# Five 32 KB half buffers and a first step for the expert weights, in place of four halves and a spare step

## The chip, the cores and the metric

The kernel runs as one program on one core of a Trainium2 chip. The metric is the device time of one execution in microseconds (us). All data are float32. A matrix multiplication runs on TensorE (PE), elementwise work on VectorE (DVE) and ScalarE (ACT), and GpSimd (POOL) and SyncE (SP) issue transfers. Sizes of transfers are given in MiB (128 partitions with 8 KB each are 1 MiB).

## The reference

A sequence of 256 tokens with 1,024 features goes through one mixing block and then through two decoder layers. Only the layers matter here:

```
for l in range(2):
    h = modulate(rms_norm(x)); p = h @ w_in[l]
    y = (retention(p), rwkv7_time_mix(p), short_conv(p))
    merged = sum(sigmoid(h @ w_gate[l,n] + b) * (y[n] @ w_branch[l,n]) for n in range(3))
    x = x + gate1 * (merged @ w_o[l])
    h2 = modulate(rms_norm(x))
    # hierarchical MoE: best group of 4, then 2 best of its 8 experts
    x = x + gate2 * sum_e weight_e * (silu(h2 @ w_gate_e) * (h2 @ w_up_e)) @ w_down_e
```

There are 32 experts for each layer. Each has a gate and an up matrix of 1024 x 512 and a down matrix of 512 x 1024, so the experts of one layer are 192 MiB of weights. All of them are read, whatever the router decides.

## The kernel before, in words

**The mixing part of a layer.** `layer_loads` is the queue of SP. It brings the 22 slabs of mixing weights (`mix_slabs_2`, 2 MiB each, the first one 1 MiB) through a ring of three slots of 16 KB for each partition. Slabs 0 to 10 are `w_in`, slabs 11 to 19 are two halves of `w_gate` and one `w_branch` for each of the three branches, and slabs 20 and 21 are the halves of `w_o`. Slab i is loaded once slab i-3 is used up (`left(i - SLOTS)`). PE uses them in this order in `merge`: gate products (L2121), branch products (L2134) and the output projection (L2159). After L2159 the router picks the experts, with a few dummy multiplications (`keep_busy`, L1533) meanwhile.

**The experts.** `experts` works in eight quads of four experts. Each quad has three groups of weights (gate, up, down), and each group consists of two halves of 32 KB for each partition (4 MiB). A half consists of four steps of 8 KB (1 MiB), each of 16 multiplications of 128 x 32 by 128 x 512 (L2484). Counted through a layer, the halves are m = 0 to 47, with m = 0, 1 the gate matrices of the first quad, 2, 3 the up and 4, 5 the down matrices.

**The buffers before.** `k.slots` holds two groups, which is four halves (128 KB). Its second slot lies partly under the ring: 48 of its 64 KB are the three ring slots, so six steps of the first group can be loaded only when the last three slabs have been used (`load_gates(1 + ...)`). `k.spare_slot` (8 KB) takes the first step of m = 4. Before the experts begin, 17 steps (17 MiB) are in place: the four halves m = 0 to 3 and that step.

**The order on SP before.** After slab 19 come waits for `y_done`, `ret_ready` and `conv_ready`, then 2 MiB of m = 0, the two halves m = 2 and 3, and the spare step, which together are 11 MiB. Slabs 20 and 21 (`w_o`) follow on the same queue. After each of slabs 19, 20 and 21 is used up, 2 MiB of m = 0 and 1 are loaded. Then the rest of m = 4 follows with the first step (`first_steps_used`) and the first half used up, and every later half as soon as the half in its place is used up (`halves_used`). The last half comes in three pieces. The first three slabs of the next layer follow when all but two halves are used.

**Other tables and rings.** The decay table of the retention (`decay_0` to `decay_3`, 512 KB) is part of `constants`, loaded once at the start. POOL issues 48 transfers of 1 MiB for the modulation weights (L441, `ada_ring`, three slots) in the first block.

Of the kernel before, what the change touches and what calls it, by code (L numbers as in the profile page):

```python
# [14 lines left out]
P = 128  # L15
# [51 lines left out]
RING_AT = int(124.25 * 1024)  # L67
# [5 lines left out]
def constants():  # L73
# [24 lines left out]
    rel = np.arange(S)[None, :] - i[:, None]  # L98
# [3 lines left out]
    out["iota"] = np.tile(np.arange(1, CAP + 1, dtype=np.float64), (P, 1))  # L102
    out["mod_8"] = (np.arange(P)[:, None] % ND == np.arange(ND)[None, :])
    out["by_8"] = (np.arange(P)[:, None] // ND == np.arange(-(P - P // ND), P)[None, :])
# [1101 lines left out]
def group_slot(k, g):  # L1206

    return k.slots[:, (g + 1) % 2, :]
# [4 lines left out]
BRANCHES = (1, 2, 0)  # L1213

# [152 lines left out]
def layer_loads(k, y, block):  # L1367
# [6 lines left out]
    def _(sp):  # L1374
# [19 lines left out]
        def load_half(g, part):  # L1394
            slot = group_slot(k, g)[:, part * GROUP // 2:(part + 1) * GROUP // 2]
            sp.dma_start(slot, expert_rows(io, l, g, part)).then_inc(sem.half_loaded[(g + 1) % 2][part][l], 16)

        def load_steps(g, part, first, count, loaded, back=0):

            at = part * GROUP // 2 + (first - back) * STEPS  # L1400
            sp.dma_start(group_slot(k, g)[:, at:at + count * STEPS], expert_rows(io, l, g, part, first, count)
                         ).then_inc(loaded, 16)

        def load_gates(i):

            load_steps(0, i // 2, i % 2 * 2, 2, sem.half_loaded[1][i // 2][l])
# [24 lines left out]
        for g in range(2, N_GROUPS):  # L1431
            if g == N_GROUPS - 3:
                rest_loads(k, y, sp)
            for part in range(2):
                if g == 2 and part == 0:
                    sp.wait_ge(sem.first_steps_used, past.first_steps_used + 1)
                    load_steps(g, part, 1, 1, sem.half_loaded[1][0][l], 1)
                    sp.wait_ge(sem.halves_used, past.halves_used + 1)
                    load_steps(g, part, 2, 2, sem.half_loaded[1][0][l], 1)
                    continue  # L1440
                sp.wait_ge(sem.halves_used, past.halves_used + 2 * (g - 2) + part + 1)
                if g == N_GROUPS - 1 and part == 1:
                    load_steps(g, part, 0, 2, sem.last_steps_loaded[0][l])
                    load_steps(g, part, 2, 1, sem.last_steps_loaded[1][l])
                    load_steps(g, part, 3, 1, sem.last_steps_loaded[2][l])
                else:
                    load_half(g, part)
# [107 lines left out]
def rwkv_inputs(k, y, block):  # L1555
# [11 lines left out]
    def _(pe):  # L1567
        y.products(pe, 6 * ND)
        pe.wait_ge(sem.lora_loaded, past.lora_loaded + 48)
# [424 lines left out]
def retention(k, y, block):  # L1994
# [55 lines left out]
    def _(dve):  # L2050
# [15 lines left out]
        at = k.columns["decay_0"][0]  # L2066
        decay = k.consts[:, at:at + R_H * S].rearrange("p (h s) -> p h s", h=R_H)
# [380 lines left out]
def experts(k, y, block):  # L2448
# [11 lines left out]
    def _(pe):  # L2460
# [11 lines left out]
        def loaded(g, part):  # L2472

            s = (g + 1) % 2
            more = 1 if s == 1 and part == 0 and g >= 2 else 0
            pe.wait_ge(sem.half_loaded[s][part][l], 16 * (g // 2 + 1 + s + more))

        def step_of_four(bank, left, half, at, j, last, back=0):

            rows = half[:, (j - back) * STEPS:(j - back + 1) * STEPS].rearrange("p (e c) -> p e c", e=QUAD)
# [6 lines left out]
        def four(bank, left, half, at, last):  # L2488
            for j in range(4):
                ins = step_of_four(bank, left, half, at, j, last)  # L2490
            return ins
# [21 lines left out]
        for q in range(N_QUAD):  # L2513
# [4 lines left out]
            halves = [[group_slot(k, 3 * q + n)[:, i * GROUP // 2:(i + 1) * GROUP // 2] for i in range(2)] for n in range(3)]  # L2518
            for half, ready in enumerate((sem.rows_left, sem.rows_right)):
                loaded(3 * q, half)  # L2520
                pe.wait_ge(ready, (past.rows_left, past.rows_right)[half] + q + 1)
                if q == 0 and half == 0:
                    for j in range(2):
                        step_of_four(0, rows[:, 0, :, :], halves[0][0], 0, j, False).then_inc(sem.first_steps_used, 1)
                    for j in range(2, 4):
                        ins = step_of_four(0, rows[:, 0, :, :], halves[0][0], 0, j, False)
                    ins.then_inc(sem.halves_used, 1)
                    continue
                four(0, rows[:, q % 2, :, :], halves[0][half], 4 * half, half == 1).then_inc(sem.halves_used, 1)
            for half in range(2):  # L2530
                loaded(3 * q + 1, half)
# [11 lines left out]
            if q == 0:  # L2543
                pe.wait_ge(sem.spare_loaded[l], 16)
                loaded(2, 0)
                for j in range(4):
                    half = k.spare_slot if j == 0 else group_slot(k, 2)
                    ins = step_of_four(1, gu_t, half[:, :], 0, j, True, 0 if j == 0 else 1)
                ins.then_inc(sem.halves_used, 1)
            else:  # L2550
                loaded(3 * q + 2, 0)
                four(1, gu_t, halves[2][0], 0, True).then_inc(sem.halves_used, 1)
            if q < N_QUAD - 1:
                loaded(3 * q + 2, 1)
# [3 lines left out]
            else:  # L2558
                pe.wait_ge(sem.last_steps_loaded[0][l], 16)
                for j in range(4):  # L2560
                    if j >= 2:
                        pe.wait_ge(sem.last_steps_loaded[j - 1][l], 16)
                    ins = step_of_four(0, gu_t, halves[2][1], 0, j, True)
# [83 lines left out]
def memory_map(k):  # L2647
# [36 lines left out]
    k.spare_slot = at("spare_slot", 36, [STEPS])  # L2684
# [15 lines left out]
    k.slots = at("expert_slots", 44.25, [2, GROUP])  # L2700

    k.squares = at("squares", 20, [2, NT, 512])
    k.square_sums, k.token_rstd = at("square_sums", 44, [2, NT]), at("token_rstd", 44 + 1 / 32, [NT])
    k.w_shift, k.spread_mod = at("w_shift", 36, [LAYERS, ND, N_G + N_E]), at("spread_mod", 40, [LAYERS, 2 * ND, ND])

    k.rest_wide = at("expert_weights_wide", 59.5, [N_E, S])
    k.rest_gate, k.rest_gu = at("gate_act", 93, [2, 2, S]), at("gate_up", 97, [2, 2, S])
# [167 lines left out]
```

## Time and profile before

| what | value |
|---|---|
| time, median of 3 runs | 2012.61 us (2012.33 to 2015.47) |
| span of the profiled execution, first to last instruction | 2009.9 us |
| TensorE busy | 1695.1 us (84%) |
| moved from HBM | 579.54 MB |
| mean over the span | 289 GB/s |
| mean granted TensorE clock | 0.920 |

The profile gives the span of the profiled execution; for what lies around the span there is only the difference to the timed runs, whose lowest is 2.4 us and whose median is 2.7 us above it. Its 40 slices are about 50 us each: the first block fills slices 1 to 6, then each layer has a stretch in which PE is nearly always busy and the transfers are light, and after it a stretch in which the DMA engines are always busy (slices 16 to 23 and 33 to 39).

### The profile page before, as it was taken

The page shows a single profiled execution, that of the slowest core. Times are in us where ns is not written, and L with a number is a line of the kernel's source. Part 1 is how long each engine was busy: PE and PEld are TensorE (multiplying, and loading weights), DVE is VectorE, ACT ScalarE, POOL GpSimd, SP SyncE. Part 2 cuts the span into 40 slices and gives each one's busy share as a digit, 9 for nine tenths or more (in the row PEclk, how much of TensorE's full clock was granted, in tenths as well). Part 3 has the DMA queues.
Part 4 walks back from the last instruction along what each step waited for, and adds up shares of the span by engine and source line. Part 5 has one row for each costly group of instructions (what it writes and reads, how often), then busy time and mean ns, then how long its engine had stood idle before and what let it go on. Part 6 is the DMA issues. An engine that isn't in the chain of part 4 may idle for free.

```text
span 2009.9 us, 26844 instructions
## 1 busy us (share of the span) xinstructions
PE 1695.1 (84%) x12123; PEld 1156.6 (58%) x12123; DVE 528.2 (26%) x975; ACT 319.6 (16%) x637; POOL 41.5 (2%) x79
## 2 busy tenths in 40 slices
PE   8998999999999996766666699999999866675666
PEld 6885877887888852212222188878888322221223
DVE  5786872633021120000000035231012100000002
ACT  2332313312211020000000042212011100000001
POOL 0010100100000000000000001000000000000000
PEclk9999999999999997778787899999999987778888
DMA  7798745203345779999999942133475899999996
GB/s 258 250 373 346 299 184 180 104 3 126 126 168 226 297 292 428 433 432 429 431 431 431 419 173 86 41 129 127 166 309 214 376 435 429 431 432 429 433 429 285
DMA packets 89735, 582.39 MB, mean 290 GB/s; under 512 B 12152, under 2 KB 14992, under 8 KB 69520
## 3 DMA queue, kind: packets, MB, share of 16 engines
q1 hardware_dynamic: 80464, 530.16, 64.7%
q0 software_dynamic: 6912, 50.33, 6.4%
q8 instruction: 99, 1.62, 0.3%
q10 hardware_dynamic: 2240, 0.11, 0.1%
q14 instruction: 20, 0.16, 0.0%
HBM read 579.54 MB, written 1.05 MB: 289 GB/s over the span
## 4 chain that ended last, share of the span: by engine, by line
PE 49%; DMA 33%; DVE 1%; issue 1%; ACT 1%
PE ps L1308 13%; DMA expert_slots<-in_w_exp_up 12%; DMA expert_slots<-in_w_exp_down 11%; DMA expert_slots<-in_w_exp_gate 10%; PE ps L2484 9%; PE ps L2121 8%; PE ps L2134 4%; PE ps L2159 3%; PE ps L1311 1%; PE ps L1789 1%; PE ps L2468 1%; PE ps L1801 1%; PE ps L1807 1%; PE ps L1759 1%; PE ps L1551 1%
## 5 line engine op out<-in xcount | busy, mean ns | idle before, releaser
L2484 PE MATMUL ps<-expert_slots,gathered 128*32 128x512 f32 x2048 | 322.6, 790 | 200.9 <-DMA expert_slots<-in_w_exp_up 111.8
L2484 PEld LDWEIGHTS ps<-expert_slots,gathered 128*32 128x32 f32 x2048 | 77.8, 139 | 435.8 <-issue 213.5
L1308 PE MATMUL ps<-h,ring 128*128 128x256 f32 x1216 | 275.5, 382 | 0.0
L1308 PEld LDWEIGHTS ps<-h,ring 128*128 128x128 f32 x1216 | 227.5, 190 | 37.0 <-issue 4.5
L2630 DVE TENSOR_TENSOR gate_up_rows<-silu_rows,ps 128x512 f32<-128x512 f32 x16 | 11.0, 688 | 749.8 <-issue 623.9
L2484 PE MATMUL ps<-expert_slots,gate_up_turned 128*32 128x512 f32 x1008 | 143.1, 719 | 75.6 <-DMA expert_slots<-in_w_exp_down 68.8
L2121 PE MATMUL ps<-h,ring 128*128 128x256 f32 x768 | 166.7, 379 | 0.0
L2121 PEld LDWEIGHTS ps<-h,ring 128*128 128x128 f32 x768 | 145.9, 190 | 19.8
L262 PE MATMUL ps<-u,ring 128*128 128x256 f32 x640 | 145.3, 382 | 0.0
L2484 PEld LDWEIGHTS ps<-expert_slots,gate_up_turned 128*32 128x32 f32 x1008 | 34.7, 128 | 172.9 <-issue 85.9
L262 PEld LDWEIGHTS ps<-u,ring 128*128 128x128 f32 x640 | 119.9, 190 | 20.4 <-issue 3.0
L316 DVE SCALAR_TENSOR_TENSOR ada_sum<-ada_ring,c_silu,ada_sum 128x1024 f32<-128x1024 f32 x84 | 107.8, 1283 | 15.0 <-DMA ada_ring<-in_w_ada 11.9
L2134 PE MATMUL ps<-y_branches,ring 128*128 128x256 f32 x384 | 83.9, 379 | 0.0
L2134 PEld LDWEIGHTS ps<-y_branches,ring 128*128 128x128 f32 x384 | 73.0, 190 | 9.9
L2575 ACT ACTIVATE gathered<-ps,row_mod 128x128 f32<-128x128 f32 x64 | 24.0, 456 | 305.2 <-PE ps L2468 305.2
L2468 PEld LDWEIGHTS ps<-pick,h_tok 128*128 128x128 f32 x512 | 58.4, 192 | 13.5 <-issue 13.5
L2468 PE MATMUL ps<-pick,h_tok 128*128 128x128 f32 x512 | 61.4, 278 | 0.0
L2504 PE MATMUL ps<-scatter,y_rows 128*128 128x256 f32 x256 | 60.0, 386 | 1.4 <-ACT y_rows L2601 1.4
L2504 PEld LDWEIGHTS ps<-scatter,y_rows 128*128 128x128 f32 x256 | 47.2, 190 | 22.6 <-issue 13.7
L2159 PE MATMUL ps<-merged,ring 128*128 128x256 f32 x256 | 58.6, 383 | 0.0
L1052 PE MATMUL ps<-mix,ring 128*128 128x256 f32 x256 | 57.2, 382 | 0.0
L2176 ACT ACTIVATE gates<-ps,layer_cols 128x256 f32<-128x256 f32 x48 | 22.7, 474 | 195.8 <-PE ps L2121 195.8
(468 smaller groups left out, 1635.8 us busy)
## 6 DMA issues: line engine op xcount, KB each, us to landing
expert_slots<-in_w_exp_up SPq DMA_DIRECT2D x32, 4096.0 KB, 33.3
expert_slots<-in_w_exp_down SPq DMA_DIRECT2D x28, 4096.0 KB, 33.7
expert_slots<-in_w_exp_gate SPq DMA_DIRECT2D x28, 4096.0 KB, 33.4
ring<-in_w_in SPq DMA_DIRECT2D x31, 2048.0 KB, 8.9
ada_ring<-in_w_ada POOLq DMA_DIRECT2D x48, 1024.0 KB, 7.5
ring<-in_w_gate SPq DMA_DIRECT2D x12, 2048.0 KB, 8.0
expert_slots<-in_w_exp_gate SPq DMA_DIRECT2D x8, 2048.0 KB, 8.6
ring<-in_w_branch SPq DMA_DIRECT2D x6, 2048.0 KB, 7.8
```

Of the source, the lines that this page charges most:

```text
L262: ins = nc.tensor.matmul(k.ps[0:w, t % 2, 0:S], slab[:, j, c:c + w], k.u_in[:, j, :], start=j == 0, stop=j == ND - 1)
L316: ins = nc.vector.scalar_tensor_tensor(acc, w, c, acc, ALU.mult, ALU.add)
L1052: ins = nc.tensor.matmul(k.ps[:, 3 + j // 2, j % 2 * S:(j % 2 + 1) * S], slab[:, m, j * P:(j + 1) * P], mix[:, 4 * row + m, :], start=Fals ...
L1308: ins = nc.tensor.matmul(k.ps[:, IN_BANK[t], 0:S], slab[:, j, c:c + w], k.h[:, j, :], start=j == 0, stop=j == ND - 1)
L2121: ins = nc.tensor.matmul(k.ps[:, t % 4, 0:S], slab[:, i, j % 4 * P:(j % 4 + 1) * P], k.h[:, i, :], start=i == 0, stop=i == ND - 1)
L2134: ins = nc.tensor.matmul(k.ps[:, 4 + t % 4, 0:S], slab[:, i, j * P:(j + 1) * P], k.y[:, BRANCHES[n], i, :], start=i == 0, stop=i == N_M - 1)
L2159: ins = nc.tensor.matmul(k.ps[:, j % 2, 0:S], slab[:, i, j % 4 * P:(j % 4 + 1) * P], merged[:, i, :], start=i == 0, stop=i == ND - 1)
L2176: nc.scalar.activation(gates[:, j, :], k.ps[:, t % 4, 0:S], ACT.Sigmoid, bias=cols["b_gate"][:, b:b + 1]).then_inc(sem.gate_stored, 1)
L2468: ins = nc.tensor.matmul(k.ps[:, 2 + b, j % 4 * P:(j % 4 + 1) * P], h2_tok[:, t, j, :], picks[:, q % 2, t, :], start=t == 0, stop=t == NT - 1)
L2484: ins = nc.tensor.matmul(k.ps[r, bank, :], left[:, at + j, r], rows[:, i, :], start=at + j == 0, stop=last and j == 3)
L2504: ins = nc.tensor.matmul(k.ps[:, 4 + j // 2, j % 2 * S:(j % 2 + 1) * S], y_rows[:, j, :], scatter[:, q % 2, :], start=q == 0 and j % 2 == ...
L2575: ins = nc.scalar.activation(rows[:, q % 2, j, :], k.ps[:, 3, j % 4 * P:(j % 4 + 1) * P], ACT.Identity, bias=shift[:, j:j + 1], scale=gain ...
```

## The change

The expert weights get one array of five halves (`k.halves`, 160 KB), which starts 8 KB lower than the slots did, and `k.first_step` (8 KB), which holds the first step of m = 0. So the first step of m = 5 can lie in the place of the first step of m = 0 from the start. The last 48 KB of the five halves are the ring: the last two steps of m = 3 and all of m = 4.

- The block behind slab 19 is now 1 MiB (first step of m = 5), 3 MiB (steps 1 to 3 of m = 0), the halves m = 1 and 2, and 2 MiB of m = 3, together 14 MiB, issued at the same place in the queue, ahead of slabs 20 and 21.
- After slab 19 is used up and the last `product_used`, the first step of m = 0 is loaded (1 MiB), and then after each of slabs 19, 20, 21 2 MiB of m = 3 and 4. So 21 steps (21 MiB) are in place.
- The rest of m = 5 (1 + 2 MiB) waits for the second step of the experts (`first_steps_used` + 2) and for the first half; m = 6 to 47 follow as before.
- The next layer's first three slabs wait for all but three halves.
- Room comes from the ring of descriptors of POOL's transfers (`dynamic_dma_scratch_size=1024`, 16384 without it), and from tables that now lie under the halves: `wa_lora`, `g_lora`, `rest_t`, and the decay table, which each layer loads anew (512 KB, behind the LoRA weights; PE and DVE wait for it with `lora_loaded` + 64). `squares` moves to other free room.

The diff, cut to its core:

```
-RING_AT = int(124.25 * 1024)
+N_HALVES = 5
+HALF = GROUP // 2
+HALVES_AT = 36.25
+RING_AT = int((HALVES_AT + 3 * 32 + 16) * 1024)
...
+def half_slot(k, m):
+    return k.halves[:, m % N_HALVES, :]
+
+def half_count(m):
+    s = m % N_HALVES
+    return 16 * (m // N_HALVES + 1 + (1 if s >= 3 or s == 0 and m >= N_HALVES else 0))
...
         for i in range(SLOTS):
             if l:
-                sp.wait_ge(sem.halves_used, past.halves_used - 2)
+                sp.wait_ge(sem.halves_used, past.halves_used - 3)
             load(i)
         for dst, src in (...
-                         (k.g_lora[:, :], io["rwkv_g_lora_2"][l])):
+                         (k.g_lora[:, :], io["rwkv_g_lora_2"][l]),
+                         (k.decay[:, :, :].rearrange("p h s -> p (h s)"), io["decay_constants"])):
             sp.dma_start(dst, src).then_inc(sem.lora_loaded, 16)
-        for i in range(SLOTS, N_MIX - 2):
+        for i in range(SLOTS, N_MIX):
             left(i - SLOTS)
             load(i)
-        sp.wait_ge(sem.y_done, past.y_done + NC)
-        sp.wait_ge(sem.ret_ready, past.ret_ready + 1)
-        sp.wait_ge(sem.conv_ready, past.conv_ready + 1)
-        load_gates(0)
-        for part in range(2):
-            load_half(1, part)
-        sp.dma_start(k.spare_slot[:, :], expert_rows(io, l, 2, 0, 0, 1)).then_inc(sem.spare_loaded[l], 16)
-        for i in range(N_MIX - 2, N_MIX):
-            left(i - SLOTS)
-            load(i)
-        for i in range(SLOTS):
-            left(N_MIX - SLOTS + i)
-            load_gates(1 + (N_MIX * (l + 1) + i) % SLOTS)
-        for g in range(2, N_GROUPS):
...
+            if i == FIRST_HALF_AFTER:
+                sp.wait_ge(sem.y_done, past.y_done + NC)
+                sp.wait_ge(sem.ret_ready, past.ret_ready + 1)
+                sp.wait_ge(sem.conv_ready, past.conv_ready + 1)
+                load_steps(N_HALVES, 0, 1, sem.first_steps_loaded)
+                load_steps(0, 1, 3, sem.half_loaded[0][l])
+                load_half(1)
+                load_half(2)
+                load_steps(3, 0, 2, sem.half_loaded[3][l])
+        for i in range(N_MIX - SLOTS, N_MIX):
+            left(i)
+            if i == N_MIX - SLOTS:
+                sp.wait_ge(sem.product_used, past.product_used + 3 * ND)
+                sp.dma_start(k.first_step[:, :], expert_rows(io, l, 0, 0, 0, 1)).then_inc(sem.first_steps_loaded, 16)
+            piece = 1 + (N_MIX * l + i) % SLOTS
+            load_steps(3 + piece // 2, piece % 2 * 2, 2, sem.half_loaded[3 + piece // 2][l])
+        sp.wait_ge(sem.first_steps_used, past.first_steps_used + 2)
+        load_steps(N_HALVES, 1, 1, sem.half_loaded[0][l])
+        sp.wait_ge(sem.halves_used, past.halves_used + 1)
+        load_steps(N_HALVES, 2, 2, sem.half_loaded[0][l])
+        for m in range(N_HALVES + 1, 2 * N_GROUPS):
+            if m == 2 * (N_GROUPS - 3):
                 rest_loads(k, y, sp)
...
+            sp.wait_ge(sem.halves_used, past.halves_used + m - N_HALVES + 1)
+            if m < 2 * N_GROUPS - 1:
+                load_half(m)
...
-    nc = bacc.Bacc("TRN2", target_bir_lowering=False, num_devices=1)
+    nc = bacc.Bacc("TRN2", target_bir_lowering=False, num_devices=1, dynamic_dma_scratch_size=1024)
```

## Rows read from the trace of the kernel before

**Rows 1.** The page, slices of 50 us: granted clock and DMA share in tenths.
```profile
PEclk9999999999999997778787899999999987778888
DMA  7798745203345779999999942133475899999996
```

**Rows 2.** The chain that ended last, by line, as shares of the span.
```profile
PE ps L1308 13%; DMA expert_slots<-in_w_exp_up 12%; DMA expert_slots<-in_w_exp_down 11%; DMA expert_slots<-in_w_exp_gate 10%; PE ps L2484 9%; PE ps L2121 8%; PE ps L2134 4%; PE ps L2159 3%; PE ps L1311 1%; PE ps L1789 1%; PE ps L2468 1%; PE ps L1801 1%; PE ps L1807 1%; PE ps L1759 1%; PE ps L1551 1%
```

**Rows 3.** The same chain in order of time: start, us, what.
```profile
783.53 6.65 PE ps L2484 x32
790.20 32.14 DMA expert_slots<-in_w_exp_gate
```

**Rows 4.** Windows: length, busy of PE, PEld, DVE, ACT, POOL; clock, DMA share, GB/s.
```profile
636.00:671.00 35.00, 35.00 (x164) 30.82 (x163) 3.65 (x9) 5.08 (x9) 0.00 (x0) 1.00 0.99 412
671.00:677.00 6.00, 6.00 (x29) 5.17 (x28) 2.74 (x7) 0.00 (x0) 0.00 (x0) 1.00 1.04 386
700.00:708.00 8.00, 8.00 (x45) 7.15 (x44) 0.97 (x2) 0.00 (x0) 0.00 (x0) 1.00 0.00 0
745.00:1139.00 394.00, 261.04 (x1649) 96.01 (x1644) 22.85 (x64) 22.84 (x46) 0.00 (x0) 0.81 1.00 431
```

**Rows 5.** Timeline of SP's queue, layer 0: start of the issue, us.
```profile
636.25 1.01 SPq L1396 DMA_DIRECT2D expert_slots<-in_w_exp_up  x2
637.30 0.54 SPq L1424 DMA_DIRECT2D spare_slot<-in_w_exp_down  x1
...
649.11 0.38 SPq L1379 DMA_DIRECT2D ring<-in_w_o  x1
...
662.92 4.92 SPq L1379 DMA_DIRECT2D ring<-in_w_o  x1
...
676.74 31.99 SPq L1401 DMA_DIRECT2D expert_slots<-in_w_exp_gate  x3
723.52 2.90 SPq L1401 DMA_DIRECT2D expert_slots<-in_w_exp_down  x2
```

**Rows 6.** DMA issues: us from issue to landing, the first two of layer 0, the last of layer 1.
```profile
spare_slot<-in_w_exp_down SPq DMA_DIRECT2D x1, 1024.0 KB, 33.7
...
ring<-in_w_o SPq DMA_DIRECT2D x1, 2048.0 KB, 27.3
...
ring<-in_w_o SPq DMA_DIRECT2D x1, 2048.0 KB, 27.4
```

**Rows 7.** Timeline of PE where `w_o` and the experts begin, layers 0 and 1.
```profile
662.73 13.98 PE L2134 MATMUL ps<-y_branches,ring 128*128 128x256 f32 x64
676.54 7.10 PE L2159 MATMUL ps<-merged,ring 128*128 128x256 f32 x32
...
722.39 13.94 PE L2484 MATMUL ps<-expert_slots,gathered 128*32 128x512 f32 x128
...
1515.56 7.14 PE L2159 MATMUL ps<-merged,ring 128*128 128x256 f32 x32
```

**Rows 8.** PE resuming after idle time (brackets), then the windows behind it.
```profile
1057.00 6.39 PE L2484 MATMUL ps<-expert_slots,gathered 128*32 128x512 f32 x32 [6.02 <-DMA expert_slots<-in_w_exp_gate]
...
1057.00:1062.00 5.00, 5.00 (x24) 1.18 (x28) 0.00 (x0) 0.00 (x0) 0.00 (x0) 0.50 1.01 429
1062.00:1063.00 1.00, 1.00 (x12) 0.20 (x4) 0.00 (x0) 0.00 (x0) 0.00 (x0) 0.70 1.07 459
1896.00:1898.00 2.00, 1.93 (x12) 0.59 (x16) 0.00 (x0) 0.00 (x0) 0.00 (x0) 0.50 0.99 426
1898.00:1899.00 1.00, 1.00 (x8) 0.20 (x4) 0.00 (x0) 0.00 (x0) 0.00 (x0) 0.57 1.06 459
```

**Rows 9.** POOL's transfers by tile: issue ns, and DVE's waits (us, times).
```profile
L441 POOL DMA_DIRECT2D ada_ring<-in_w_ada x48: 527/527/760, 44.8 to 267.7; - x48
...
  DMA ada_ring<-in_w_ada: 16.5, 15
```

**Rows 10.** Timeline of PE in the first us.
```profile
26.87 17.65 PE L262 MATMUL ps<-u,ring 128*128 128x256 f32 x80
```

More of the change, by code:

```diff
@@ L97, in constants, with decay_constants @@
     out["inv_freq"] = (np.float32(10000.0) ** (-(np.arange(64, dtype=np.float32)) / np.float32(64)))[i % 64][:, None]
-    rel = np.arange(S)[None, :] - i[:, None]
+    out["iota"] = np.tile(np.arange(1, CAP + 1, dtype=np.float64), (P, 1))
+    out["mod_8"] = (np.arange(P)[:, None] % ND == np.arange(ND)[None, :])
+    out["by_8"] = (np.arange(P)[:, None] // ND == np.arange(-(P - P // ND), P)[None, :])
+    return {k: np.asarray(v, np.float32) for k, v in out.items()}
+def decay_constants():
+    rel = np.arange(S)[None, :] - np.arange(P)[:, None]
+    out = {}
     for h in range(R_H):
@@ L1213 @@
 BRANCHES = (1, 2, 0)
+FIRST_HALF_AFTER = N_MIX - 3
 def in_slabs(k, l):
@@ L1392, in left @@
                 sp.wait_ge(sem.w_o_done, past.w_o_done + 4 * (i - N_IN - 9 + 1))
[L1394 to L1402, printed above, removed]
@@ L1431, in _ @@
-        for g in range(2, N_GROUPS):
-            if g == N_GROUPS - 3:
-                rest_loads(k, y, sp)
[L1434 to L1447, printed above, removed]
+            if i == FIRST_HALF_AFTER:
[7 more added lines that the diff above has]
+                load_steps(3, 0, 2, sem.half_loaded[3][l])
@@ L2470, in gather, with loaded, step_of_four @@
                 ins.then_inc(sem.gathered, 1)
[L2472 to L2481, printed above, removed]
+        def loaded(m):
+            pe.wait_ge(sem.half_loaded[m % N_HALVES][l], half_count(m))
+        def step_of_four(bank, left, rows, at, j, last):
+            rows = rows.rearrange("p (e c) -> p e c", e=QUAD)
             for i in range(QUAD):
@@ L2489, in four @@
             for j in range(4):
-                ins = step_of_four(bank, left, half, at, j, last)
+                ins = step_of_four(bank, left, half[:, j * STEPS:(j + 1) * STEPS], at, j, last)
             return ins
@@ L2517, in _ @@
                 pe.wait_ge(sem.y_rows_stored, past.y_rows_stored + 2 * q)
-            halves = [[group_slot(k, 3 * q + n)[:, i * GROUP // 2:(i + 1) * GROUP // 2] for i in range(2)] for n in range(3)]
+            halves = [[half_slot(k, 6 * q + 2 * n + i) for i in range(2)] for n in range(3)]
             for half, ready in enumerate((sem.rows_left, sem.rows_right)):
-                loaded(3 * q, half)
+                loaded(6 * q + half)
                 pe.wait_ge(ready, (past.rows_left, past.rows_right)[half] + q + 1)
                 if q == 0 and half == 0:
[L2523 to L2526, printed above, removed]
+                    pe.wait_ge(sem.first_steps_loaded, 32 * (l + 1))
+                    for j in range(4):
+                        weights = halves[0][0][:, j * STEPS:(j + 1) * STEPS] if j else k.first_step[:, :]
+                        ins = step_of_four(0, rows[:, 0, :, :], weights, 0, j, False)
+                        if j < 2:
+                            ins.then_inc(sem.first_steps_used, 1)
                     ins.then_inc(sem.halves_used, 1)
@@ L2530, in _ @@
             for half in range(2):
-                loaded(3 * q + 1, half)
+                loaded(6 * q + 2 + half)
                 four(1, rows[:, q % 2, :, :], halves[1][half], 4 * half, half == 1).then_inc(sem.halves_used, 1)
@@ L2542, in _ @@
             pe.wait_ge(sem.gu_t_ready, past.gu_t_ready + q + 1)
[L2543 to L2552, printed above, removed]
+            loaded(6 * q + 4)
+            four(1, gu_t, halves[2][0], 0, True).then_inc(sem.halves_used, 1)
             if q < N_QUAD - 1:
-                loaded(3 * q + 2, 1)
+                loaded(6 * q + 5)
                 four(0, gu_t, halves[2][1], 0, True).then_inc(sem.halves_used, 1)
@@ L2683, in memory_map @@
     k.pick, k.scatter = at("pick", 3.5, [2, NT, QUAD, CAP]), at("scatter", 32, [2, S])
-    k.spare_slot = at("spare_slot", 36, [STEPS])
+    k.first_step = at("first_step", 20, [STEPS])
     k.gathered = at("gathered", 16, [2, ND, P])
@@ L2742, in kept @@
     k.row_mod = k.sb("row_mod", [P, LAYERS, 2, ND])
-    k.rest_t = k.sb("rest_t", [P, S])
     k.overflow = k.sb("overflow", [1, 1], I32)
```

55 lines of the change are left out of this document (30 added, 25 removed).

## The prediction

> **What bounds the kernel now.** I read the page's slices first. In two stretches of about 400 us the DMA engines are busy in every slice while the granted clock is at 0.7 to 0.8, and outside them the clock is full and the DMA share mostly 0.3 to 0.7 [rows 1]. The chain of waits names the three kinds of expert transfer with a third of the span, and PE's products with the rest [rows 2]; in order of time it alternates, 6.65 us of PE, then 32 us of a transfer that PE waits for [rows 3]. So the experts are bound by the transfers and the mixing part by PE. The windows give the rate: from 745 to 1139 us DMA share 1.00 and 431 GB/s, with PE busy 261 of 394 us [rows 4]. One MiB costs 1.0486 / 0.431 = 2.43 us there, a half of 4 MiB 9.73 us. Layer 1 shows the same pattern 839 us later [rows 6, 7], so all below is worked out for one layer and doubled.
>
> In such a stretch the end is (moment at which the stream of transfers becomes continuous) + (MiB not yet in place) x 2.43 us. The reader should therefore look at two places: how much is in place when the experts begin, and when they begin. They begin at 722.39 [rows 7] with 17 MiB in place, and 175 MiB x 2.43 = 425 us follow. The DMA engines stand still just before, for instance from 700 to 708 us, when PE is fully busy [rows 4]. Free DMA time is there; free room is not.
>
> **The change, part by part.**
>
> *More in place.* 21 MiB instead of 17 at the start of the experts leave 171 MiB to stream: -4 x 2.43 = -9.7 us. Nothing in the stream itself changes: a half is released when PE has used it, PE is ahead and waiting in every group, and the DMA share is already 1.00, so a fifth buffer makes it no faster. Are the 21 MiB really in place in time? The last 2 MiB are issued when the last slab of `w_o` is used, as before: by 676.74 + 31.99 = 708.7 [rows 5], 13.7 us ahead of the experts, for 4.9 us of transfer. The extra first step (1 MiB) is issued a good 30 us before that, in a stretch where the engines soon run dry [rows 4]. So this term is fully earned, if the start is not moved.
>
> *The longer block ahead of `w_o`.* This is the step that I consider decisive. The block behind slab 19 is issued at 635.8 to 637.8, and the first slab of `w_o` at 649.11 on the same queue [rows 5]. The slab lands 27.3 us later, at 676.4, although 2 MiB take about 5 us; the last transfer ahead of it, the spare step, landed at 637.30 + 33.7 = 671.0 [rows 5, 6]. So the queue serves them in order and the slab's 5.4 us at 386 GB/s start when the block is through [rows 4]. PE ends the last branch product at 662.73 + 13.98 = 676.7 and goes on with `w_o` [rows 7]: the slab is in time by 0.3 us, in layer 1 (landing 27.4 us after the issue, PE at 1515.56) by about as little. In the new kernel the block has 14 MiB instead of 11. The 3 MiB cost 3 x 2.43 = 7.3 us, the slab lands at 683.7, and PE, which has nothing else to do (L2159 is next in its order, and its products feed residual, router and experts, all in series), stands still for 7.3 - 0.3 = 7.0 us. Bounds: 0, if the slab isn't behind the block, and 7.3. I take 7.0. The second slab is wanted four tiles after the first, two of which take 7.10 us [rows 7], so at least 14 us later, and lands 5.4 us behind the first; that its issue holds SP for some us (4.92 now, [rows 5]), longer then, costs nothing until 676.74, where SP waits anyway.
>
> *The clock after the standstill.* After waits of 6 us PE resumes at half clock (1.2 instead of 2.4 GHz): resumed at 1057.00, it has 0.50 up to 1062 and 0.70 in the slice behind, so about 5.6 us at half speed, 2.8 us lost; another case (resumed at 1896.07) has it until 1898.9, 1.4 us lost [rows 8]. `w_o` right behind the standstill is PE-bound, so this goes on the path. Bounds 0 and 3.1; I take 2.4, nearer the longer case, since a standstill of 7 us is at least as long as both.
>
> *The stream starts a step later.* Its first piece now waits for the second step of the experts instead of the first. 128 multiplications take 13.94 us [rows 7], a step of 16 is 0.87 us: +0.9 us. The next piece (2 MiB, behind the first half) waits as before, so it is not more; 0 if the pieces overlap better.
>
> *Sum for a layer:* 7.0 + 2.4 + 0.9 - 9.7 = +0.6 us, and +1.2 us for both.
>
> *The rest, costed at nothing.* The 512 KB of decay table leave the start: 0.524 MB at the lowest rate of rows 4, 386 GB/s, 1.4 us less there, but PE runs its products without a gap in that stretch [rows 10], which hides it; bound -1.4 us once. In each layer they come behind the LoRA weights, which PE wants only after six tiles of `w_in`, some 6 x 3.5 us by the pace of L2159 [rows 7], while three slabs (5 MiB, 12 us) and these tables (1.5 MiB, 3.6 us) land; bound +1.2 us a layer (0.524 / 0.431) if that cover were gone. The next layer's first slabs are issued earlier but stay behind the last expert pieces in the same queue: 0. `squares`, `rest_t` and the semaphores move or merge without an instruction more. `first_step` waits for a `product_used` that comes 1 us after the wait before it. The smaller descriptor ring is a rival below.
>
> *Against the Trainium skill.* The row says 431 GB/s [rows 4]. The Trainium skill, DMA: Bandwidth & Descriptors, section Where 436 GB/s comes from, says that for transfers from HBM the HBM side binds at about 358 GB/s for a core. By that, as an estimate, 4 MiB in place would save 11.7 us and 3 MiB ahead of `w_o` cost 8.8 us, a sum of 8.5 + 2.4 + 0.9 - 11.7 = +0.1 us a layer. The trace does not agree with it here; I go by the row, and the sign hardly hangs on it, since both large terms scale together.
>
> **The number.** Against the profiled execution: 2009.9 + 1.2 = 2011.1 us span; the median of the timed runs is 2.7 us above the span of before, so 2013.8 us. A measurement of this kernel can tell about 0.2%, 4 us, from no change: its three runs spread over 3.1 us.
>
> **Rivals.**
>
> *A: `w_o` is not delayed.* The transfers ahead are spread over engines that could run apart, or the wait is covered. For each layer there remain 0.9 - 9.7 = -8.8 us: 2009.9 + 2.7 - 17.6 = 1995.0 us. For it: the free DMA time before the experts is there [rows 4]. Against it: 27.3 us to land for a transfer whose own bytes take 5.4 [rows 4, 6], twice. The Trainium skill, DMA: Bandwidth & Descriptors, section Queues, rings and completion order, says that completion is not FIFO for an issuing engine though each DMA engine takes its descriptors in order; by that a slab could at most gain on the slowest engine of the block, and the trace shows no such gain. Chance 0.11.
>
> *B: the standstill comes, but the clock stays up, and the start gains its 1.4 us.* 2 x (7.0 + 0.9 - 9.7) - 1.4 = -5.0: 2007.6 us. For the clock every long wait in the trace speaks against it [rows 8]. Chance 0.07.
>
> *C, the other side: the descriptor ring of POOL is too small.* The 48 transfers have issues of 0.53 us each, and DVE already waits 15 times for their landing, 16.5 us in all [rows 9]. If an issue must first wait for descriptors to be given back, each of those 15 waits grows by that delay d, and DVE's sums are in its order ahead of the block's own work: +15 d. It decides from d = 0.2 us: 1.2 + 15 x 0.2 = 4.2 us. At d = 0.53 (the issue doubles) it is +8 us, 2021.8 us. 
>
> *D, within the forecast's mechanism:* everything at its upper bound, 2 x (7.3 + 3.1 + 0.9 - 9.7) = +3.2, 2015.8 us.
>
> **How the numbers follow.** Forecast (standstill, clock, step, each within its bounds) 0.72, from 2 x (7.0 + 0 + 0.9 - 9.7) = -3.6 to +3.2, that is 2009.0 to 2015.8. A 0.11, B 0.07, C 0.10. The range should leave out A and the larger half of C: from B's 2007.6, less 0.6 for the scatter of runs, 2007.0, to C at d = 0.3, 1.2 + 4.5 = 5.7, 2018.3. Faster by over 0.2% (below 2008.6): A, most of B and a little of the forecast, 0.19. Slower by over 0.2% (above 2016.6): most of C and a tail of D with a layer's table late, 0.15. Within: 0.66.
>
> **What the profile after would show.** Right: L2159 begins about 7 us after the last L2134, with a DMA of `w_o` as releaser, in both layers; `w_o` to landing near 34.6 us; clock 0.5 for some us behind it; the experts begin 9.4 us later after the same start of the layer; from there to the last expert landing 9 us less. Wrong: `w_o` lands as early as before (A), clock 1.00 behind the standstill (B), POOL's issues longer than 0.53 us or DVE waiting more than 16.5 us for `ada_ring` (C). What would make the number wrong most is the margin: two terms of nearly 10 us with opposite signs stand against each other, and 2 us on either in each layer leaves the 0.2%.

## The result, and the profile after

The changed kernel takes 2017.92 us (median of 20 runs, 2014.75 to 2022.79), the one before 2013.38 us (20 runs, 2010.71 to 2016.04). The ratio is 1.0022, with a 95% interval of 1.0015 to 1.0029: slower by 4.5 us, about at the 0.2% that the prediction called the limit. The prediction was 2013.8 us, with a range of 2007.0 to 2018.3, and the highest chance for no change that can be told; the kernel before was taken at 2012.6 us there, from its first three runs. The span of the profiled execution went from 2009.9 to 2014.7 us, +4.8.

First the page: the clock and DMA slices, which answer to [rows 1], and the group of `w_o`'s products.

```profile
PEclk9999999999999998878887899999998987877888
DMA  7798745203346859999999942133476799999996
...
L2170 PE MATMUL ps<-merged,ring 128*128 128x256 f32 x256 | 63.2, 405 | 14.2 <-issue 14.2
```

The pattern of the whole is the same. New is the idle time of 14.2 us ahead of `w_o`'s products (`L2170` is the L2159 of before; the branch product L2134 is now L2145 and the experts' L2484 is L2491). The timeline of PE says where it lies; these rows answer to [rows 7].

```profile
663.35 13.98 PE L2145 MATMUL ps<-y_branches,ring 128*128 128x256 f32 x64
684.39 8.79 PE L2170 MATMUL ps<-merged,ring 128*128 128x256 f32 x32 [7.06 <-issue]
693.01 0.38 PE L2152 MATMUL ps<-constants,x 128*128 128x128 f32 x2
...
731.92 1.07 PE L2491 MATMUL ps<-first_step,gathered 128*32 128x512 f32 x8
...
1525.00 10.01 PE L2170 MATMUL ps<-merged,ring 128*128 128x256 f32 x32 [7.19 <-issue]
```

PE ends the branch product at 677.33 and stands still until 684.39, in layer 1 from 1517.81 to 1525.00. Then the same 32 multiplications take 8.79 and 10.01 us where they took 7.10 and 7.14 [rows 7]. The label `issue` means only that the profile found no releaser. What was late is read from SP's queue (these rows answer to [rows 5]: the start of the issue, its us; a row with x2 runs from the start of the first to the end of the second, any wait between them included):

```profile
636.41 0.42 SPq L1412 DMA_DIRECT2D expert_halves<-in_w_exp_down  x1
636.88 1.01 SPq L1412 DMA_DIRECT2D expert_halves<-in_w_exp_gate  x2
637.93 1.01 SPq L1412 DMA_DIRECT2D expert_halves<-in_w_exp_up  x2
649.73 24.86 SPq L1395 DMA_DIRECT2D ring<-in_w_o  x2
```

and from the DMA issues between 645 and 655 us (us from issue to landing, which answers to [rows 6]):

```profile
ring<-in_w_o SPq DMA_DIRECT2D x1, 2048.0 KB, 34.6
```

So the slab lands at 649.73 + 34.6 = 684.3, and PE starts 0.1 us later. The last piece of the block, issued at 638.5, lands 40.4 us later, at 678.9, and the slab 5.4 us behind it, as in the kernel before. (The last row of the queue is a merged one: the first issue took 0.38 us, then SP waited until slab 18 was used up, and the second issue took 11.04 us from 663.55.) The windows across the standstill and behind it (columns as in [rows 4]) show that the DMA engines are busy throughout and that the clock is at 0.50 when PE comes back:

```profile
677.00:683.00 6.00, 0.33 (x2) 0.00 (x0) 0.85 (x2) 0.00 (x0) 0.00 (x0) 0.82 1.04 385
684.00:687.00 3.00, 2.61 (x6) 2.19 (x7) 0.00 (x0) 0.00 (x0) 0.00 (x0) 0.50 1.05 387
...
745.00:1139.00 394.00, 258.63 (x1711) 99.19 (x1706) 26.72 (x75) 24.33 (x50) 0.00 (x0) 0.82 1.00 431
...
1525.00:1530.00 5.00, 5.00 (x12) 3.97 (x13) 0.00 (x0) 0.00 (x0) 0.00 (x0) 0.50 1.05 404
```

The row of 745 to 1139 us is the stretch of the experts: 431 GB/s, as in [rows 4]. The fifth buffer made the stream no faster.

**The ledger.** From the starts of instructions in PE's timeline the whole difference is found, place by place. The columns are the start of the gate products of a layer, of `w_o`, of the experts, and of the sum of squares that opens the next stage (in us):

| | gates | `w_o` | experts | next stage |
|---|---|---|---|---|
| before, layer 0 | 552.22 | 676.54 | 722.39 | 1157.97 |
| after, layer 0 | 552.85 | 684.39 | 731.92 | 1160.08 |
| before, layer 1 | 1391.22 | 1515.56 | 1561.46 | 1996.96 |
| after, layer 1 | 1393.33 | 1525.00 | 1573.76 | 2001.66 |

From the gates to the experts it is 170.17 us before and 179.07 after in layer 0, 170.24 and 180.43 in layer 1: +8.9 and +10.2. From the experts to the next stage it is 435.58 and 428.16, then 435.50 and 427.90: -7.4 and -7.6. From 1157.97 to the gates of layer 1 it is 233.25 in both. The first block differs by 0.6. The sum is 0.6 + 8.9 - 7.4 + 10.2 - 7.6 = 4.7 us, with the span's 4.8.

### The profile page after: what moved, and what is told of

It is laid out like the page before. It is cut to its first block, busy times and chain, and to the rows that moved or that the text cites. A ratio compares the mean times of both kernels' runs of the same rounds, so it can differ in the third digit from the quotient of the medians.

```text
span 2014.7 us, 26852 instructions
## 1 busy us (share of the span) xinstructions
PE 1689.9 (84%) x12123; PEld 1159.2 (58%) x12123; DVE 528.2 (26%) x975; ACT 319.7 (16%) x637; POOL 41.8 (2%) x79
## 4 chain that ended last, share of the span: by engine, by line
PE 50%; DMA 32%; issue 1%; DVE 1%; ACT 1%; SPq 0%
DMA expert_halves<-in_w_exp_down 17%; PE ps L1324 13%; DMA expert_halves<-in_w_exp_up 10%; PE ps L2132 8%; PE ps L2491 8%; DMA expert_halves<-in_w_exp_gate 4%; PE ps L2145 4%; PE ps L2170 3%; PE ps L2511 1%; PE ps L1327 1%; PE ps L2479 1%; PE ps L1800 1%; PE ps L1812 1%; PE ps L1818 1%; PE ps L1770 1%
## 5 line engine op out<-in xcount | busy, mean ns | idle before, releaser
L2491 PE MATMUL ps<-expert_halves,gathered 128*32 128x512 f32 x2032 | 313.1, 775 | 196.5 <-DMA expert_halves<-in_w_exp_up 119.4
L2491 PEld LDWEIGHTS ps<-expert_halves,gathered 128*32 128x32 f32 x2032 | 76.0, 137 | 425.2 <-issue 202.3
L2491 PE MATMUL ps<-expert_halves,gate_up_turned 128*32 128x512 f32 x1024 | 141.9, 704 | 77.0 <-DMA expert_halves<-in_w_exp_down 69.1
L2491 PEld LDWEIGHTS ps<-expert_halves,gate_up_turned 128*32 128x32 f32 x1024 | 34.2, 127 | 172.5 <-issue 83.1
L2145 PE MATMUL ps<-y_branches,ring 128*128 128x256 f32 x384 | 83.9, 379 | 0.0
L2145 PEld LDWEIGHTS ps<-y_branches,ring 128*128 128x128 f32 x384 | 73.1, 190 | 9.8
L2170 PE MATMUL ps<-merged,ring 128*128 128x256 f32 x256 | 63.2, 405 | 14.2 <-issue 14.2
L2170 PEld LDWEIGHTS ps<-merged,ring 128*128 128x128 f32 x256 | 50.8, 203 | 22.1 <-issue 15.0
```

The source lines that it names most:

```text
L2145: ins = nc.tensor.matmul(k.ps[:, 4 + t % 4, 0:S], slab[:, i, j * P:(j + 1) * P], k.y[:, BRANCHES[n], i, :], start=i == 0, stop=i == N_M - 1)
L2170: ins = nc.tensor.matmul(k.ps[:, j % 2, 0:S], slab[:, i, j % 4 * P:(j % 4 + 1) * P], merged[:, i, :], start=i == 0, stop=i == ND - 1)
L2491: ins = nc.tensor.matmul(k.ps[r, bank, :], left[:, at + j, r], rows[:, i, :], start=at + j == 0, stop=last and j == 3)
```

## The experiments

The first question is whether the 3 MiB ahead of `w_o` are all that spoils the gain. The theory (standstill by order in the queue, then the clock) and rival A (it isn't the queue) part if the same bytes are issued at another place.

**Part of the block behind slab 20.** All ten kernels compute the whole reference. Here 8 MiB stay ahead of `w_o`, and 6 MiB go between its two slabs; buffers, tables and the 21 MiB are as in the changed kernel:

```
             if i == FIRST_HALF_AFTER:
...
                 load_half(1)
+            if i == FIRST_HALF_AFTER + 1:
                 load_half(2)
                 load_steps(3, 0, 2, sem.half_loaded[3][l])
```

> The changed kernel with its 14 MiB of early expert weights in two parts: 8 MiB (first step of m = 5, steps 1 to 3 of m = 0, half m = 1) behind slab 19 as now, the other 6 MiB (half m = 2, two steps of m = 3) behind slab 20, the first half of w_o. Nothing else changes; the same 21 MiB are in place. Standstill theory: the first w_o slab lands near 669, 7 us before PE wants it, the second near 687, wanted at 692. The 7.1 us standstill and the half clock behind it go; what stays is the 7.5 us a layer that the stretch from the experts' start to the layer's end became shorter in the changed kernel. Time: 2 x 7.5 = 15 us under the kernel before, about 1998 where before is 2013.4, ratio 0.9925. Rival (the loss is in the experts' stretch, by the buffers' places or their order): no gain over the changed kernel, ratio 1.002. Rival (the second slab is late instead): a standstill of a few us before the fifth tile of w_o, ratio 0.996 to 0.999.

Measured: 1998.33 us (5 runs), ratio 0.9931 (0.9918 to 0.9945), span 1995.4. Its rows of SP's queue and of PE:

```profile
636.24 0.42 SPq L1412 DMA_DIRECT2D expert_halves<-in_w_exp_down  x1
636.71 1.00 SPq L1412 DMA_DIRECT2D expert_halves<-in_w_exp_gate  x2
649.56 0.38 SPq L1395 DMA_DIRECT2D ring<-in_w_o  x1
649.98 11.93 SPq L1412 DMA_DIRECT2D expert_halves<-in_w_exp_up  x2
663.37 0.38 SPq L1395 DMA_DIRECT2D ring<-in_w_o  x1
```

```profile
663.18 13.98 PE L2146 MATMUL ps<-y_branches,ring 128*128 128x256 f32 x64
676.99 7.07 PE L2171 MATMUL ps<-merged,ring 128*128 128x256 f32 x32
...
722.82 1.07 PE L2492 MATMUL ps<-first_step,gathered 128*32 128x512 f32 x8
...
1150.80 3.62 PE L1563 MATMUL ps<-h,constants 128*128 128x256 f32 x16
```

The slab lands 20.3 us after its issue, no idle time is printed ahead of `w_o`, and the 32 multiplications take 7.07 us. The second slab lands 26.5 us after its issue, at 689.9, and is wanted by the fifth tile at 692.7, so the rival of a late second slab is out too, by 2.8 us. From the gates to the experts it is 170.15 us in both layers, as before the change, and from there to the next stage 427.98 and 428.21, where the changed kernel has 428.16 and 427.90. So the loss is that of the order, the gain is that of the 21 MiB, and one can have the second without the first. 6 MiB less ahead of the slab bring its landing forward by 34.6 - 20.3 = 14.3 us, 2.38 us for each MiB.

**A milder move: 12 MiB ahead.** Only the last 2 MiB go behind slab 20.

```
                 load_half(2)
+            if i == FIRST_HALF_AFTER + 1:
                 load_steps(3, 0, 2, sem.half_loaded[3][l])
```

> The changed kernel with only the last 2 MiB of the early block (two steps of m = 3) moved behind slab 20, so 12 MiB stay ahead of the first half of w_o, against 11 before the change and 14 after it. Standstill theory: one MiB more than before is 2.4 us, less the 0.3 us of slack, so PE stands still 2.1 us before L2170. If the clock falls only after longer idle time nothing is added: 2.1 - 7.5 = -5.4 us a layer, ratio 0.9946, about 2002.5. If the clock falls after so short a gap too: +2.4 us a layer, ratio 0.997, about 2007. Rival (the first slab isn't served in order, and its lateness depends on something else than the MiB ahead): the standstill stays at 7 us or goes wholly.

Measured: 2004.06 us (5 runs), ratio 0.9953 (0.994 to 0.9967), span 2002.3.

```profile
679.78 7.14 PE L2171 MATMUL ps<-merged,ring 128*128 128x256 f32 x32 [1.98 <-issue]
...
679.00:685.00 6.00, 5.22 (x24) 4.65 (x25) 0.48 (x1) 0.00 (x0) 0.00 (x0) 1.00 0.97 394
```

The slab lands after 29.5 us, and PE waits for 1.98 us (2.23 in layer 1). Behind this shorter wait the 32 multiplications take 7.14 us, with the granted clock at 1.00 from 679 to 685 us: it did not fall. The expectation without a fall of the clock was 2.1 us of waiting and 2002.5 us in all: the wait held, and the time was 1.6 us longer.

**The whole block behind slab 20.** The first slab of `w_o` is then free of it, the second is behind 14 MiB.

```
-            if i == FIRST_HALF_AFTER:
+            if i == FIRST_HALF_AFTER + 1:
```

> The changed kernel with the whole block of 14 MiB (and its three waits) behind slab 20 instead of slab 19, so it starts at 650 instead of 636 and the first half of w_o has nothing ahead of it, but the second has all 14 MiB. Standstill theory with the queue served in order: no standstill before the first tile; the second slab lands at about 649.7 + 2 + (2 + 14) x 2.43 + 5.4 = 696, wanted at about 692.3, so a standstill of some 3.7 us before the fifth tile, and with the clock some 5.7 us a layer: 5.7 - 7.5 = -1.8 us a layer, ratio 0.998, about 2010; without a fall of the clock -3.8 us a layer, ratio 0.996. Rival (the block's length ahead of w_o doesn't matter): as with the block in two parts, ratio 0.9925.

Measured: 2014.25 us (11 runs), ratio 1.0001 (0.9992 to 1.001), span 2012.7.

```profile
651.79 0.37 SPq L1395 DMA_DIRECT2D ring<-in_w_o  x1
...
665.60 0.38 SPq L1395 DMA_DIRECT2D ring<-in_w_o  x1
```

```profile
679.22 7.07 PE L2170 MATMUL ps<-merged,ring 128*128 128x256 f32 x32
...
700.52 5.33 PE L2170 MATMUL ps<-merged,ring 128*128 128x256 f32 x16 [5.40 <-DMA ring<-in_w_o]
...
700.00:705.00 5.00, 4.48 (x13) 3.73 (x14) 0.00 (x0) 0.00 (x0) 0.00 (x0) 0.62 1.04 441
```

The first tiles start on time. The fifth waits for 5.40 us, where 3.7 had been worked out: the second slab lands 34.9 us after 665.60, at 700.5. The 14 MiB had been taken at 2.43 us each; from the landing of the first slab (8.0 us after 651.79) to that of the block's last piece at 695.1 they took 35.3 us, 2.5 each. Behind the wait a tile of 16 multiplications takes 5.33 us in place of 3.70, and the granted clock from 700 to 705 us is 0.62. The wait has moved with the block, and here the profile names the slab itself as the releaser. From the gates to the experts it is 732.25 - 554.90 = 177.35 us, 7.2 more than before, and in layer 1 7.6 more; the stretch of the experts gives 7.4 and 7.2 back. So the time is that of before, and the 2010 us of the expectation, from a loss of 5.7 us a layer, were missed.

**The clock by itself.** In the changed kernel PE multiplies constants while it waits for `w_o` (15 pairs, nobody reads the result):

```
+        keep_busy(k, pe, 1, 15)
         ... the loop over w_o's tiles (L2170)
```

> The changed kernel with 15 dummy multiplications of 128x128 by 128x256 on PE (6.7 us at full clock by the same helper's row in the router) between the last branch product and the wait for the first half of w_o; the transfers are untouched. They fill the 7.1 us standstill and nothing else. Clock theory: the standstill stays, the granted clock behind it is 1.00, and the first two tiles of w_o take 7.0 us again instead of 8.8 and 10.0: 1.8 + 3.0 = 4.8 us less than the changed kernel, 2013.1 where it is 2017.9, ratio to before 1.000. Rival (the clock falls for another reason, or the dummies push the first product back): no gain, ratio 1.002 or more.

Measured: 2014.05 us (11 runs), ratio 1.0008 (0.9998 to 1.0018), span 2009.6. First PE, then the windows:

```profile
676.35 6.64 PE L1544 MATMUL ps<-constants 128*128 128x256 f32 x30
683.93 7.17 PE L2171 MATMUL ps<-merged,ring 128*128 128x256 f32 x32 [0.94 <-DMA ring<-in_w_o]
```

```profile
676.00:684.00 8.00, 7.06 (x34) 5.89 (x32) 0.85 (x2) 0.00 (x0) 0.00 (x0) 1.00 1.03 381
684.00:690.00 6.00, 6.00 (x28) 5.30 (x29) 0.48 (x1) 0.00 (x0) 0.00 (x0) 1.00 1.07 419
```

The slab is as late as it was (35.0 us after its issue), and the clock is at 1.00. From the gates to the experts it is 177.83 and 177.80 us in place of 179.07 and 180.43, so 3.9 us of the two layers' loss were the clock. The time is back at that of before: the experts begin 7.7 and 7.6 us later than before the change, and their stretch is 8.1 and 7.5 us shorter.

**The descriptor ring of POOL.** This is rival C, tried on the kernel of before with nothing else changed:

```
-    nc = bacc.Bacc("TRN2", target_bir_lowering=False, num_devices=1)
+    nc = bacc.Bacc("TRN2", target_bir_lowering=False, num_devices=1, dynamic_dma_scratch_size=1024)
```

> The kernel before with dynamic_dma_scratch_size=1024 and nothing else. Rival C (the smaller descriptor ring of POOL's transfers costs time): POOL's issues longer than 527 ns or DVE waiting clearly more than 16.5 us for ada_ring, the first layer's first table load (at 314.6 us before, 315.2 in the changed kernel) at 315.2 or later, span up by as much. If the ring costs nothing: 527 ns, about 16.5 us, the same span within 1 us, and the 0.6 us that the changed kernel has lost by the end of the first block come from something else.

A single run gave 2017.55 us and a span of 2015.8, with nearly all of the difference in the first block: the sum of squares of layer 0 begins at 322.16 instead of 316.56. The issues of POOL (min/median/max in ns) and the waits for `ada_ring` (us, count) in this run:

```profile
L441 POOL DMA_DIRECT2D ada_ring<-in_w_ada x48: 527/530/742, 44.7 to 269.8; - x48
  DMA ada_ring<-in_w_ada: 19.5, 17
```

The issues are as long as before [rows 9], the waits 3 us longer. Is it the ring? The same kernel was timed in 11 runs, and beside it the kernel of before under a name of its own, as a measure of what two identical kernels differ by.

> The kernel before with dynamic_dma_scratch_size=1024 again, now timed in rounds. Its single look had a span of 2015.8 us against 2009.9, all of the difference in the first block (sum of squares of the first layer at 322.2 instead of 316.6 us). Rival C (the small ring costs): ratio 1.002 to 1.003 in all rounds, and the first block long again. If the difference is the scatter of executions, the ratio is 1.000 within 0.001, since the stretch from the first layer to the end is the same as before.

> The kernel before itself, unchanged, as a control on the same chip: ratio 1.000 within 0.001. Its profile tells how much the first block varies by itself: if the sum of squares of the first layer comes anywhere between 316 and 322 us, and the two layers take 841.4 and 839.0 us between the same instructions again, the first block's differences say nothing of the change, and the layers' differences of a few tenths of a us do.

With the ring: 2013.34 us (11 runs), ratio 0.9989 (0.9981 to 0.9998). The kernel of before again: 2013.84 us (12 runs), ratio 0.9995 (0.9986 to 1.0004). So the small ring costs nothing. The start of layer 0 was at 319.31 and 316.00 in these two profiles, with 18.8 us of waits for `ada_ring` in the first, while the medians of their timed runs are 0.5 us apart. The first run was one execution out of a scatter. In the changed kernel the same rows read 527/527/874 ns and 16.8 us.

**The 21 MiB by themselves.** The fast version again, but with 17 MiB in place: the 4 MiB of m = 4 are loaded only when the first step is used up. Everything else of the change stays.

```
-            load_steps(3 + piece // 2, piece % 2 * 2, 2, sem.half_loaded[3 + piece // 2][l])
+            if 1 + (N_MIX * l + i) % SLOTS == 1:
+                load_steps(3, 2, 2, sem.half_loaded[3][l])
+        sp.wait_ge(sem.first_steps_used, past.first_steps_used + 1)
+        load_steps(4, 0, 2, sem.half_loaded[4][l])
+        load_steps(4, 2, 2, sem.half_loaded[4][l])
```

> The kernel with the block in two parts, but with 17 MiB in place instead of 21, as before the change: the 4 MiB of half m = 4 are loaded only behind the first step of the experts, at the head of the stream, in time for their use. Same buffers, same order otherwise. It prices the 4 MiB by themselves: by the rate of the stream 9.7 us a layer, so the stretch grows from 428.1 to 437.8 less about 0.9 for the start that is again behind the first step, near 437, and the time from 1998.3 to about 2016, ratio to before 1.001. If the value of 4 MiB in place is only the 7.5 us seen, the stretch is 435.6 and the time that of the kernel before.

Measured: 2014.98 us (10 runs), ratio 1.0007 (0.9998 to 1.0017). The start of the experts and of the sum of squares behind them:

```profile
725.30 1.06 PE L2495 MATMUL ps<-first_step,gathered 128*32 128x512 f32 x8
...
1160.71 3.62 PE L1566 MATMUL ps<-h,constants 128*128 128x256 f32 x16
```

The stretch of the experts is 1160.71 - 725.30 = 435.41 us, against 435.58 before the change and 427.98 with 21 MiB. In layer 1 it is 435.35 against 435.50 and 428.21. So five buffers, tables and ring together are worth nothing that can be told, and the 4 MiB 7.4 and 7.1 us. The expectation had named 2016 us by the rate of the stream and the time of before by the 7.5 us seen; it was the second.

**Why 7.4 and not 9.7?** Two single runs of the fast version, each with one change. In the first the next layer's first slabs wait for two halves more (`halves_used` - 1 in place of - 3), in case they take room from the last expert pieces.

> The kernel with the block in two parts (8 and 6 MiB); in addition the next layer's first slabs wait for all but one half (halves_used - 1 instead of - 3), so nothing of the next layer stands in the queue while the last halves stream. The stretch from the experts' start to the next layer's sum of squares is 435.6 us in the kernel before and 428.1 with 21 MiB in place: 7.5 us less for 4 MiB that are worth 9.7. If the missing time is lost to the early ring slabs beside the last pieces, this stretch gets up to 1 us shorter in layer 0, with layer 1, which has no such loads, as before. If not, it stays at 428.1, or the next layer's first products start late because slab 0 comes late.

Time 2001.08 us, stretch 1155.13 - 726.88 = 428.25 us. Layer 1, which has no such slabs behind it, has 427.77. Nothing is won in layer 0 in this one run; the slabs don't seem to be in the way.

In the second the first piece of the stream, 1 MiB, waits together with the 2 MiB behind it for the first half.

```
-        sp.wait_ge(sem.first_steps_used, past.first_steps_used + 2)
-        load_steps(N_HALVES, 1, 1, sem.half_loaded[0][l])
         sp.wait_ge(sem.halves_used, past.halves_used + 1)
+        load_steps(N_HALVES, 1, 1, sem.half_loaded[0][l])
```

> The kernel with the block in two parts; the first piece of the stream (step 1 of m = 5) waits for the first half (T + 3.5, with T the experts' start) instead of the second step (T + 1.7), together with the 2 MiB behind it. It changes the moment at which the stream starts by 1.7 us and nothing else. If the stream is continuous from its start to the last landing, the stretch of 428.1 us grows by about 1.7 us in each layer, span 1995.4 + 3.4. If a later start is caught up somewhere (a pause of the DMA engines in the first 40 us), it grows by less.

Time 2003.11 us, stretch 1156.76 - 728.50 = 428.26 us. The piece lands 1.6 us later against the start of the experts (8.5 us behind it, not 6.9), and the stretch grows by only 0.3 us, in layer 1 not at all (428.17 against 428.21). A later start of the stream by some 1.6 us was thus mostly made up for within it, in this one run. Both times lie over the 1998.33 of the fast version mostly because layer 0 began later in these executions: at 320.65 and 322.36 us in these profiles, against 318.23.

## Why the prediction was right, and where its sum was off

**The standstill.** Forecast 7.0 us a layer, with the slab landing near 34.6 us after its issue. Measured 7.06 and 7.19, and 34.6. The order in the queue was tried at 8, 12 and 14 MiB, where the slab's landing came after 20.3, 29.5 and 34.6 us, and with the whole block behind the first slab, where that landed after 8.0 us. Rival A is out.

**The clock.** Forecast 2.4 us a layer. Measured 8.79 - 7.10 = 1.7 and 10.01 - 7.14 = 2.9, 4.6 for both against 4.8. The run with the multiplications of constants shows that it is the clock and not the data: the slab is late all the same, and the 32 multiplications take 7.17 us. Rival B is out. The size differs between the two layers by more than a microsecond, and the prediction could only give its bounds. Its argument from the long waits held for the waits of 7 us; the run with 12 MiB ahead shows that one of 2 us doesn't count as long.

**The 4 MiB.** This is the term that was mis-sized. The prediction had 0.9 - 9.7 = -8.8 us a layer, for the step and the MiB; measured are -7.4 and -7.6, together 2.6 us less than forecast. With 0.6 from the first block it makes up the difference between +1.2 and the +4.7 of the ledger, the standstill and clock adding the last tenths (2 x 0.1 more standstill, 0.2 less clock, and 0.3 more of PE's work ahead of it). Where it went in layer 0 is read from the landings of the stream against the start of the experts: the first 15 MiB have landed 41.7 us behind it before the change and 43.0 after, which is 1.3 where 0.9 was forecast, and the last landing is at 432.0 and 424.7. Between them there are 160 and 156 MiB, 40 and 39 halves: 390.3 and 381.7 us, 9.76 and 9.79 for each, where most halves take 9.71. In layer 1 it lies elsewhere: the first 15 MiB have landed 41.4 us behind the start before and 43.8 after, 2.4 in place of 0.9, and from there a half takes 9.76 and 9.75 us. In both layers it comes in single steps: now and then a half needs about 1 us more than the others, and in layer 1 one of these is among the first 15 MiB (landings at 1597.1 and 1607.8). PE's resumptions show one of them, first in the kernel before, then in the one after:

```profile
841.81 6.47 PE L2484 MATMUL ps<-expert_slots,gathered 128*32 128x512 f32 x32 [3.51 <-DMA expert_slots<-in_w_exp_up]
861.23 5.30 PE L2484 MATMUL ps<-expert_slots,gate_up_turned 128*32 128x512 f32 x32 [4.29 <-DMA expert_slots<-in_w_exp_down]
```

```profile
842.96 6.19 PE L2491 MATMUL ps<-expert_halves,gathered 128*32 128x512 f32 x32 [4.36 <-DMA expert_halves<-in_w_exp_up]
863.28 6.27 PE L2491 MATMUL ps<-expert_halves,gate_up_turned 128*32 128x512 f32 x32 [5.46 <-DMA expert_halves<-in_w_exp_down]
```

Two halves apart it is 19.42 us in the one and 20.32 in the other. The kernel before has such steps too, at other places, and a layer has one or two of them more or less. Nothing here settles what makes them: the two single runs, on the next layer's slabs and on the first piece, changed the stretch by 0.3 us at most in layer 0. About 1 us a layer of the missing gain stays open. From the experts' start to the last landing it is 7.3 us less in layer 0, where the prediction said 9.

**The rest.** The decay table in each layer was costed at nothing: from the sum of squares to the gates of layer 1 it is 233.25 us in both kernels. The gain of 1.4 us at the start, which the forecast left out, doesn't show in a first block that began layer 0 between 316.0 and 322.4 us in the profiles of all kernels. Rival C is out by the timed run with the ring alone. The weighing of about 358 GB/s, at which by the Trainium skill (DMA: Bandwidth & Descriptors, section Where 436 GB/s comes from) the HBM side binds, against the row's 431 goes to the row again: the trace after doesn't agree with that section, with 431 GB/s in its stretch of 394 us, and the 2.38 us for each MiB ahead of the slab are 441 GB/s (the 14 MiB of the block as a whole took 35.2 us, 417 GB/s). All of this is with one core at work; no run here has a second one streaming.

The chances put 0.66 on no change that can be told. What was measured is 0.22%, with an interval of 0.15 to 0.29% that holds the limit of 0.2% and leaves out zero: the mechanism was right, and the sum of two terms of nearly 10 us came out 3.5 us too low. The prediction had said that 2 us on either would leave the 0.2%. That the time lies in the stated range is in part luck. The forecast's own bounds ended at 2015.8 us, 3.2 us above the kernel before; measured are 4.5 us above it, and 2017.92 is in the range only because its upper end was drawn for rival C, which the runs rule out. The bounds failed where the 4 MiB had none: their 9.7 us stood in every case of the sum as a fixed term, and the step and the 4 MiB together gave 1.3 us a layer less than was taken.

## What to carry to other kernels

When a prefetch is made larger, look for the next needed transfer on the same queue and give it its own line: bytes ahead of it, divided by the rate, against the time that its user has in hand. Here that margin was 0.3 us, and moving 6 of 14 MiB behind the needed slab turned a loss of 0.22% into a gain of 0.69% with the same buffers. A single profile can be off by 5 us in a part that the change doesn't touch, so a small cost that one run shows needs timed runs and a run of the unchanged kernel beside them.

## What the runs showed of the hardware

- One queue served these bulk transfers in order to within a microsecond: 3 MiB more ahead of a 2 MiB slab moved its landing from 27.3 to 34.6 us, 6 MiB fewer to 20.3, and with 8, 11, 12 or 14 MiB ahead the slab landed 5.4 us behind the last of them.
- Issuing can hold SP when much is under way. Behind 14 MiB the first issue of `w_o` took 0.38 us and the second 11.04. With 8 MiB ahead of the first and 6 MiB between them both took 0.38, and the two issues of the 6 MiB 11.93 instead; with 12 MiB ahead the one issue of 2 MiB between them took 19.39. None of it was on the path: behind these three, the second slab landed at 689.6, 689.9 and 690.3 us and was wanted at 701.8, 692.7 and 695.6.
- PE stood still for 2.0 to 2.2 us and came back at full clock, after 7.1 and 7.2 us it came back at half of it (0.50, 1.2 GHz), and after 5.4 us it had 0.62 over the next 5 us. This cost 1.6 to 2.9 us in PE-bound work. Multiplications of constants in the wait kept it at 1.00. In the stretch of the experts, where PE had stood still in every group before, 3.51 us were followed by half clock too (0.50 from 841.81 to 845 us in the kernel before).
- The first block of identical kernels scatters by some 3 us between executions: with the small ring alone layer 0 began at 322.16 and 319.31 us in two profiles, and PE's wait for `ada_rows` ahead of it was 5.06 us in the one and 2.35 in the other.
